# Expert products by plain float32 matmuls on column strips, with whole weight rows as chunks

**Trace summary.** How to read it: one execution, slowest core, us unless ns; L and a number is a source line. 1 busy time by engine, 2 the same in 40 slices (tenths; PEclk the granted TensorE clock), 3 DMA queues, 4 the chain that set the end, 5 groups by cost and what they waited for, 6 DMA issues and landing times.

```text
span 1806.7 us, 24212 instructions
## 1 busy us (share of the span) xinstructions
PE 1750.4 (97%) x8673; PEld 1232.6 (68%) x8673; DVE 1423.4 (79%) x1392; ACT 1120.3 (62%) x1198; POOL 377.7 (21%) x188
## 2 busy tenths in 40 slices
PE   6999999999999896999999999999999999999996
PEld 3767777778888785666666666666666666666664
DVE  3788445367775857989989989989989989989984
ACT  4533222266666544777777777777777777777773
POOL 1455212000000000023023033033033033033031
PEclk9999999999999998999999999999999999999998
DMA  9454734313221438999999999999999999999993
GB/s 329 161 198 149 259 104 160 94 65 93 85 70 34 152 135 281 366 379 378 387 380 377 385 379 377 384 379 379 381 379 381 380 374 384 382 377 383 382 373 112
DMA packets 267731, 506.14 MB, mean 280 GB/s; under 512 B 12125, under 2 KB 32949, under 8 KB 267673
## 3 DMA queue, kind: packets, MB, share of 16 engines
q1 hardware_dynamic: 259072, 484.74, 74.2%
q0 software_dynamic: 8000, 20.47, 4.3%
q10 hardware_dynamic: 600, 0.15, 0.0%
HBM read 485.90 MB, written 19.42 MB: 280 GB/s over the span
## 4 chain that ended last, share of the span: by engine, by line
PE 92%; DVE 3%; ACT 1%; POOL 1%; DMA 1%; issue 1%; SPq 0%; DVEq 0%; ACTq 0%; POOLq 0%
PE banks L1727 27%; PE banks L1728 27%; PE banks L1729 27%; PE banks L1957 2%; PE banks L1944 2%; PE banks L1868 2%; PE banks L1752 1%; PE banks L2106 1%; DMA raw<-in_w_ada 1%; PE banks L1906 0%; PE banks L2091 0%; PE banks L1771 0%; PE banks L2052 0%; POOL qk_swp L1634 0%; DVE var L1161 0%
## 5 line engine op out<-in xcount | busy, mean ns | idle before, releaser
L1598 DVE TENSOR_TENSOR w_lo<-raw_x,w_hi 128x2048 fp32r<-128x2048 f32 x192 | 437.6, 2286 | 63.3 <-ACT w_hi L1068 61.5
L1598 DVE TENSOR_TENSOR w_lo<-raw,w_hi 128x2048 fp32r<-128x2048 f32 x189 | 430.9, 2287 | 35.2 <-ACT w_hi L1068 31.5
L1068 ACT ACTIVATE w_hi<-raw 128x2048 fp32r<-128x2048 f32 x189 | 363.0, 1921 | 110.6 <-PE banks L1729 108.4
L1068 ACT ACTIVATE w_hi<-raw_x 128x2048 fp32r<-128x2048 f32 x192 | 368.2, 1918 | 83.2 <-PE banks L1729 81.9
L1727 PE MATMUL banks<-w_hi,xe_hi 128*80 128x512 f32 x1024 | 405.1, 396 | 0.9 <-DVE xe_lo L1552 0.9
L1728 PE MATMUL banks<-w_hi,xe_lo 128*80 128x512 f32 x1024 | 403.1, 394 | 0.0
L1729 PE MATMUL banks<-w_lo,xe_hi 128*80 128x512 f32 x1024 | 399.3, 390 | 0.0
L1703 POOL DMA_INDIRECT out<-yeg,idx_l x32 | 146.6, 4581 | 830.6 <-DVE yeg L1560 830.6
L1727 PE MATMUL banks<-w_hi,h_hi 128*128 128x512 f32 x560 | 225.6, 403 | 3.8 <-DVE w_lo L1090 2.9
L1729 PE MATMUL banks<-w_lo,h_hi 128*128 128x512 f32 x560 | 219.2, 391 | 0.0
L1728 PE MATMUL banks<-w_hi,h_lo 128*128 128x512 f32 x560 | 219.0, 391 | 0.0
(11 more groups left out here) (246 smaller groups left out, 2040.1 us busy)
## 6 DMA issues: line engine op xcount, KB each, us to landing
raw<-in_w_gate_e SPq DMA_DIRECT2D x80, 1024.0 KB, 7.1
raw_x<-in_w_down_e SPq DMA_DIRECT2D x80, 1024.0 KB, 7.7
raw<-in_w_up_e SPq DMA_DIRECT2D x64, 1024.0 KB, 7.2
raw_x<-in_w_up_e SPq DMA_DIRECT2D x64, 1024.0 KB, 7.0
raw_x<-in_w_gate_e SPq DMA_DIRECT2D x48, 1024.0 KB, 6.5
raw<-in_w_down_e SPq DMA_DIRECT2D x48, 1024.0 KB, 7.8
raw<-in_w_in SPq DMA_DIRECT2D x26, 1024.0 KB, 5.4
raw<-in_w_ada SPq DMA_DIRECT2D x22, 1024.0 KB, 7.4
```

Source lines behind the costliest of these rows:

```text
L1068: nc.scalar.activation(w_hi[:, j % NSPLIT], raw_slot(slot), ACT.Copy).then_inc(hi_done, 1)
L1598: nc.vector.tensor_tensor(w_lo[:, j % NSPLIT], raw_slot(EXPERT_SLOT[j % NRAWE]), w_hi[:, j % NSPLIT], ALU.subtract).then_inc(lo_done, 1)
```

**Timings so far.**

- median of 2 runs: 1810.24 us
- the profiled execution's own time: 1808.47 us
- its span: 1806.7 us
- TensorE busy: 1750.4 us (97%)
- VectorE busy: 1423.4 us (79%)
- ScalarE busy: 1120.3 us (62%)
- GpSimd busy: 377.7 us (21%)
- mean of HBM traffic over the span: 280 GB/s
- chain of waits: TensorE 92%

**Reference program.**

```python
def expert_choice_moe(h, w_router, w_gate, w_up, w_down):
    cap = max(1, EC_CAPACITY_FACTOR * N // N_EXPERTS)      
    aff = jax.nn.softmax((h @ w_router).astype(jnp.float32), axis=-1)
    gates, idx = lax.top_k(aff.transpose(0, 2, 1), cap)
    def one(hb, gb, ib):
        xe = hb[ib]
        hid = silu(einsum('ecd,edf->ecf', xe, w_gate)) * einsum('ecd,edf->ecf', xe, w_up)
        ye = einsum('ecf,efd->ecd', hid, w_down) * gb[..., None]
        return zeros_like(hb).at[ib.reshape(-1)].add(ye.reshape(-1, D))
...
x = x + gate2 * expert_choice_moe(h2, w_router, w_gate_e, w_up_e, w_down_e)
```

**Change tried.** The experts' weights and tokens are no longer split: each product is one float32 matmul on `raw` data. The output of a matmul goes to a strip of partitions, which is also a strip of the array's columns: latent tokens (64) use two strips of 64, with other weight columns in each, context tokens (16, padded with zeros to 32) four strips of 32. A chunk is now one whole row block of gate or up ([128, 2048]) or two of down ([128, 2, 1024]), so that the runs are 8 KB and 4 KB; twelve buffers hold them, and a buffer is free when TensorE has read it (`chunk_read`). Token and hidden transposes, the hidden product, the gates and the scatters follow the new layout: one latent scatter of 128 rows and four context scatters of 16 rows for each expert. The conversions of the first expert chunks leave the part before.

```diff
-EXPERT_SLOT = [2, 0, 1] + list(range(NRAW, NRAWE))
+ES = 16
+STRIP = 32
+COLS_X = CAP_L + STRIP
+PARTS = (2, 0, 1)
+EXPERT_SLOT = [2, 0, 1] + [NRAWE + i for i in range(4, 8)] + list(range(NRAW, NRAWE)) + [NRAWE + 2, NRAWE + 3]
+NEX = len(EXPERT_SLOT)
...
     def expert_source(e, i):
-        if i < 16:
-            w, fb, half = (w_gate, w_up)[i // 2 % 2], i // 4, i % 2
-            return w[e, :, half * CK:half * CK + CK, fb * CW:fb * CW + CW] if isinstance(e, int) else \
...
+        if i < ES:
+            w, k = (w_gate, w_up)[i // KT], i % KT
+            return w[e, :, k, :] if isinstance(e, int) else w[bass.ds(e, 1), :, k, :].rearrange("e p n -> p (e n)")
+        k = slice(2 * (i - ES), 2 * (i - ES) + 2)
+        return w_down[e, :, k, :] if isinstance(e, int) else w_down[bass.ds(e, 1), :, k, :].rearrange("e p k n -> p (e k) n")
...
             def expert_loads(e, last):
...
-                    sp.wait_ge(lo_done, e * EC + (NSP + i + 1))
-                    sp.dma_start(raw_slot(slot), src).then_inc(raw_in[slot], 16)
+                    sp.wait_ge(chunk_read, e * EC + (i + 1))
+                    sp.dma_start(expert_buffer(j % EC), src).then_inc(raw_in[EXPERT_SLOT[j % NEX]], 16)
...
+            def expert(e):
+                act.wait_ge(chunk_read, e * EC + KT)
+                for part in PARTS:
+                    nc.scalar.activation(sg[:, part, :], bank(part), ACT.Silu).then_inc(sg_ready, 1)
+                for n, part in enumerate(PARTS):
+                    act.wait_ge(ht_done, e * 3 + (n + 1))
...
+                    nc.scalar.activation(out, src, ACT.Copy).then_inc(ht_ready, 1)
...
-            def scatter(e, half):
+            def scatter(e):
+                pool.wait_ge(yeg_ready, 2 * e + 1)
...
+                pool.indirect_dma_start(y_half, bass.IndirectOffsetOnAxis(ap=idx_l[:, e:e + 1], axis=0), yeg_l[:, :], None,
+                                        compute_op=ALU.add).then_inc(yl_added, 16)
...
+                for i in range(4):
+                    pool.indirect_dma_start(y_quarter, bass.IndirectOffsetOnAxis(ap=idx_c[i][:, e:e + 1], axis=0),
+                                            yeg_c[STRIP * i:STRIP * i + CAP_C, :], None, compute_op=ALU.add).then_inc(yc_added, 16)
...
+            def in_strips(out, left, right, width, first, last, rows=STRIP):
+                for i in range(P // rows):
+                    done = nc.tensor.matmul(out[rows * i:rows * i + rows, 0:width], left(i), right(i), start=first, stop=last)
+                return done
+
+            def hidden_part(b, part, k, w):
+                if part == 2:
+                    return in_strips(bank(b + part), lambda i: xe[:, k, CAP_L:COLS_X], lambda i: w[:, CW * i:CW * i + CW], CW, k == 0, k == KT - 1)
+                return in_strips(bank(b + part), lambda i: xe[:, k, 0:CAP_L],
+                                 lambda i: w[:, CW * (2 * part + i):CW * (2 * part + i) + CW], CW, k == 0, k == KT - 1, CAP_L)
+
+            def down_tile(f, w):
+                in_strips(bank(6), lambda i: hT_l[:, f, :], lambda i: w[:, CW * i:CW * i + CW], CW, f == 0, f == FE // P - 1, CAP_L)
+                return in_strips(bank(7), lambda i: hT_c[:, f, :], lambda i: w[:, CW // 2 * i:CW // 2 * i + CW // 2],
+                                 CW // 2, f == 0, f == FE // P - 1)
...
             def expert(e, first, last_e):
...
-                        for k in range(CK):
...
-                            last = split3(ps, xe_hi[:, c], xe_lo[:, c], w_hi[:, s, k, :], w_lo[:, s, k, :], kk == 0, kk == KT - 1)
...
+                    if i < ES - 1:
+                        for part in PARTS:
+                            last = hidden_part(3 * (i // KT), part, i % KT, w)
+                        last.then_inc(chunk_read, 1)
...
+                    else:
+                        for k in range(2):
+                            last = down_tile(2 * (i - ES) + k, w[:, k, :])
+                        last.then_inc(chunk_read, 1)
```

More of the change, by code:

```diff
@@ L71 @@
 RAW_SLOT = [OWN_SLOT[n] if n in OWN_SLOT else (n - 2 if n > NRAW else n) % NRAW if n < 2 * FIRST_K else n % NRAW if n < 2 * FIRST_B else n % 2 for n in range(PRE)]
-EXPERT_SLOT = [2, 0, 1] + list(range(NRAW, NRAWE))
-RAW_BEFORE = [RAW_SLOT.count(s) for s in range(NRAWE)]
+NOWN = 8
+RAW_BEFORE = [RAW_SLOT.count(s) for s in range(NRAWE + NOWN)]
 def raw_before(n):
@@ L354, in trunk_program @@
     y_c = O_y.rearrange("b p d -> p b d")
-    y_half = [O_ys.rearrange("b t (s c) -> (b t s) c", c=CW), O_y.rearrange("b t (s c) -> (b t s) c", c=CW)]
+    y_half = O_ys.rearrange("b t (s c) -> (b t s) c", c=CW)
+    y_quarter = O_y.rearrange("b t (s c) -> (b t s) c", c=CW // 2)
     def tiles(d):
@@ L393, in trunk_program @@
     w_lo = place("w_lo", [P, NSPLIT, CK, CW], F32R)
-    raw_k = [place(f"raw_k{i}", [P, 2, CK, CW], offset=at[0] - (2 + NSPLIT * i) * 4 * CK * CW) for i in range(2)]
+    raw_k = [place(f"raw_k{i}", [P, 2, CK, CW], offset=at[0] - int(2 + NSPLIT * i) * 4 * CK * CW) for i in (0, 1, 0.5, 1.5)]
     MID = at[0]
@@ L490, in trunk_program @@
     affC = [place(f"affC{i}", [E, CTX]) for i in range(2)]
-    others = place("others", [CAP_L, E])
-    older = place("older", [CAP_L, E])
-    chosen = place("chosen", [CAP_L, E])
+    others = place("others", [P, E])
+    older = place("older", [P, E])
+    chosen = place("chosen", [P, E])
     assert at[0] <= KEEP + 4 * (5 * NT + 2 * NPAST) * P
     at[0] = KEEP + 4 * (5 * NT + 2 * NPAST) * P + 8 * D
-    gate_l = place("gate_l", [2 * E, CAP_L])
+    gate_l = place("gate_l", [2 * E, 2 * CAP_L])
     idx_ul = place("idx_ul", [2 * E, CAP_L], U32)
[L499 to L502, removed]
+    idx_fl = place("idx_fl", [2 * E, 2 * CAP_L])
+    gate_r = place("gate_r", [2 * E, 2 * CAP_L])
+    idx_rl = place("idx_rl", [2 * E, 2 * CAP_L])
+    gate_x = place("gate_x", [E, CAP_C])
+    gate_sx = place("gate_sx", [E, 4, STRIP])
     idx_ux = place("idx_ux", [E, CAP_C], U32)
@@ L510, in trunk_program @@
     shift_x = place("shift_x", [P, KT, CAP])
-    gate2 = place("gate2", [CAP, D])
-    yeg = place("yeg", [CAP, D])
+    gate2_l = place("gate2_l", [P, CW])
+    gate2_c = place("gate2_c", [P, CW // 2])
+    yeg_l = place("yeg_l", [P, CW])
+    yeg_c = place("yeg_c", [P, CW // 2])
+    xm = place("xm", [P, KT * CAP])
     assert at[0] <= LOW
     at[0] = KEEP
[L515 to L521, removed]
-    idx_g = place("idx_g", [CAP, E], U32)
[L523 to L526, removed]
+    xe = place("xe", [P, KT, COLS_X])
+    hT_l = place("hT_l", [P, FE // P, CAP_L])
+    hT_c = place("hT_c", [P, FE // P, STRIP])
+    sg = place("sg", [P, 3, CW])
+    hid = place("hid", [P, 3, CW])
+    idx_g = place("idx_g", [CAP, E], U32)
+    idx_l = place("idx_l", [P, E], U32)
+    idx_c = [place(f"idx_c{i}", [CAP_C, E], U32) for i in range(4)]
+    gate_l2 = place("gate_l2", [P, E])
+    gate_c4 = place("gate_c4", [P, E])
+    assert at[0] <= WORK - 512
     xg = place("xg", [CAP, D], offset=WORK)
@@ L544, in sems @@
             return [sem(n) for n in names.split()]
-        raw_in = [sem(f"raw_in{i}") for i in range(NRAWE + len(OWN_SLOT))]
+        raw_in = [sem(f"raw_in{i}") for i in range(NRAWE + NOWN)]
         hi_done, lo_done, chunk_read = sems("hi_done lo_done chunk_read")
@@ L591, in trunk_program @@
         lgb_ready, lge_ready, aff_ready, top_ready, idx_ready, idxg_ready = sems("lgb_ready lge_ready aff_ready top_ready idx_ready idxg_ready")
-        ampx_ready, xg_in, xt_done, xm_done, xs_done = sems("ampx_ready xg_in xt_done xm_done xs_done")
-        xeh_done, xe_ready, sg_ready, hid_ready, ht_done, hth_ready, ht_ready = sems("xeh_done xe_ready sg_ready hid_ready ht_done hth_ready ht_ready")
+        ampx_ready, xg_in, xt_done, xm_done = sems("ampx_ready xg_in xt_done xm_done")
+        xe_ready, sg_ready, up_done, hid_ready, ht_done, ht_ready = sems("xe_ready sg_ready up_done hid_ready ht_done ht_ready")
         yeg_ready, gate2_in = sems("yeg_ready gate2_in")
-        y_added = [sem(f"y_added{i}") for i in range(2)]
+        yl_added, yc_added = sems("yl_added yc_added")
         block = ctx.enter_context(nc.Block())
@@ L626, in token_bank, with expert_loaded @@
         def token_bank(e, half):
-            return 6 if isinstance(e, int) and e == 0 and half else 7
+            return (7, 6)[half] if isinstance(e, int) and e == 0 else (5, 3)[half]
+        def expert_loaded(e, i):
+            slot = EXPERT_SLOT[i % NEX]
+            return raw_in[slot], e * (16 * EC // NEX) + 16 * (RAW_BEFORE[slot] + i // NEX + 1)
         def wait_emptied(eng, step):
@@ L714, in _ @@
                 load_expert(i)
+            sp.wait_ge(p2_done, P2.index(("W", NT - 1, 0)) + 1)
+            for i in range(3, 7):
+                load_expert(i)
             for p, t in enumerate(ORDER):
[L716 to L719, removed]
                 sp.wait_ge(x2_ready, p + 1)
@@ L723, in _ @@
```

(184 more changed lines are left out.)

74 lines of the change are left out of this document (13 added, 61 removed).

**Predicted.** TensorE was taken to bound the experts, DMA close behind. 1.8 us less for each of 16 experts (29 us), about 6 gained at the start and 3 lost at the end: 32 us less, 1778 us, 80% range 1735 to 1835.

**After the run.** The edit cost 5.1% of the run time.

The changed kernel takes 1902.59 us (median of 2 runs, 1901.85 to 1903.33) against 1810.24 us: ratio 1.0508, 95% interval 1.0483 to 1.0533, slower by 5%. The forecast was 1778 us.

The account below looks back on a forecast made before the run.

Parts of the forecast that it names:

- TensorE bounds the experts: Experts' stage: TensorE never idle, 70.60 us of 70.60; ScalarE and VectorE lose the splitting, which alone brings nothing.
- A round of 512 columns takes 0.88 us, one of 256 columns 0.46: Expert matmuls: estimated round prices; gate and up 48 rounds, 42.2 us; down 16 of each, 21.4 us.
- The sum: One expert: 42.2 us gate and up, 21.4 down, about 2.5 transposes and waits; 1.8 us less, times 16: 29 us.
- A first round costs 1.00 us and a further one 0.85: Conditioning's four-strip matmuls in the kernel before: two rounds hold TensorE 1.85 us, one round 1.00 us.
- An expert takes 66.1 us against 67.9: Experts' stage: each of sixteen experts 1.8 us shorter, 29 us in all.
- the prediction's own figure for rounds at 0.85 us: Whole kernel: with rounds at 0.85 us it would fall to about 1750 us.
- DMA is close behind: Experts' weight loads: 25.17 MB at 381 GB/s would take 66.1 us an expert; twelve buffers and longer rows only help.
- The start gains about 6 us: Before the first expert matmul: more chunks loaded ahead, no split of tokens and weights first; about 6 us gained.
- The end loses about 3 us: After the last expert: four context scatters in a row cost about 3 us.
- The way to the other side: Experts: strips of 64 overlap less, or 256-column rounds take 0.85 us; expert 72 us, kernel about 1870; slower over 2%: 0.16.

**Why the prediction was wrong.**

**Main cause.** The kernel got slower because the new expert matmuls change between strips of 64 columns (latent tokens) and strips of 32 (context tokens) about twice in each of the 16 gate and up chunks and 16 down tiles of an expert. Call a round the matmuls that fill the array's columns once: two strips of 64 or four of 32. Each change costs about 0.145 us of TensorE's time: a down tile (one latent and one context round) took 1.58 us with the changes and 1.29 without, a chunk (two latent rounds and one context round) 2.86 and 2.575. The next weight loads begin 0.43 us ahead of their matmuls where the width stays, and only together with the first of them where it changes. With the latent tokens in four strips of 32 too, the kernel took 1761.2 us instead of 1902.6, 8.8 us less for each of 16 experts, and 2.7% less than the kernel before. With only the order turned round in every other chunk and tile, which halves the changes and leaves every matmul as it is, it took 1833.5 us, half of the way. (32 times 0.29 us would be 9.3 us for an expert. The last tile has one change and not two, and with one width TensorE waits 0.2 us for VectorE; the rest of the difference is not accounted for.)

The Trainium skill has a rule for such changes: in "TensorEngine Tiling (Array Packing)", Key Properties, it says that changing the tiling mode, not just the tile, drains TensorE. The traces here agree for the change between strips of 64 and of 32 columns, and put its price at 0.145 us, beside rounds of 0.86 and 0.43 us.

Point by point:

- *TensorE bounds the experts, and taking the split off ScalarE and VectorE brings nothing by itself*: as forecast. VectorE fell from 79% to 27% busy and ScalarE from 62% to 20%, and TensorE stayed busy for 1173.0 of 1174.1 us.
- *A round of 512 columns takes 0.88 us, one of 256 columns 0.46, times the number of rounds*: here the prediction failed. The sum took a round's price from conditioning matmuls, 32 columns wide, and had no term for what a change of width costs. With one width the rounds measured 0.86 and 0.43 us, so the prices were right to within a few hundredths; mixed, the pair of a down tile cost 1.58 us instead of 1.34, and the three rounds of a chunk 2.86 instead of 2.64.
- *A first round costs 1.00 us and a further one 0.85*: so the prediction read the conditioning in the kernel before, where one round held TensorE for 1.00 us and two for 1.85. The extra 0.15 us stood there with matmuls of 128 columns on both sides. It is as large as the 0.145 us of a change here, but the sum allowed only 0.03 us a round for it (0.88 for 0.85). In the experts two of the three rounds of a chunk, and both of a tile, stand before a change. No run shows that the two costs are one.
- *An expert takes 66.1 us against 67.9*: it took 73.4. With one width it took 64.6 us (1221.61 - 1157.01), less than the estimate; the prediction's own figure for rounds at 0.85 us, about 1750 us for the whole, is near the 1761.2 us of that kernel. The forecast was 32 us less than before, and the span grew by 94.8. Of these 127 us the experts make 116 (29 us less forecast, 86.8 more measured), the start 8 and the end 3.
- *DMA is close behind, and at 381 GB/s an expert's weights would take 66.1 us*: 381 GB/s was not the limit with the longer rows. The kernel with one width moved 405 GB/s from 1200 to 1300 us, and TensorE did not wait for it. Whether the rows of 2 KB of the kernel before would have capped there was not tried.
- *The start gains about 6 us*: it lost 1.9 us. Before, TensorE waited only 0.92 us for the split of the tokens, as 18 transposes of the identity, which fill the time there in both kernels, covered the rest; so there was no more than that to gain. After, the transposes of the first gathered tokens began 1.3 us later. From the first of the 18 to the first expert matmul it then took 3.7 us, at a granted clock of 0.61. In the kernel with one width it took 2.1 us at 1.00, and the first expert matmul started at 705.00 us, 0.25 us later than before. Why the gather landed later, and why the clock was lower in the profiled execution, is open.
- *The end loses about 3 us*: it lost 6.
- *The way to the other side: if strips of 64 overlap less well, or the eight weight loads hold a 256-column round at 0.85 us, an expert needs 72 us and the kernel 1870*: near in size by luck, as neither reason held. Strips of 64 overlap as well as strips of 32 (a second latent round adds 0.86 us), and the eight weight loads of a 256-column round add nothing to be seen (0.43 us with them, half of the 512-column round).

The losses at both ends, read from the timelines of the kernels. Before, at the gather and the first expert matmul, then from the last matmul on:

```profile
701.09 0.78 PE L2091 MATMUL banks<-ident_sb,xg 80*128 80x80 f32 x8 [0.36 <-DMA xg<-xn_scr,idx_g]
...
704.75 0.46 PE L1727 MATMUL banks<-w_hi,xe_hi 128*80 128x512 f32 x1 [0.92 <-DVE xe_lo L1552]
...
1792.07 0.69 DVE L1560 TENSOR_TENSOR yeg<-banks,gate 80x512 f32<-80x512 f32 x1 [6.70 <-PE banks L1729]
1793.03 1.43 POOL L1703 DMA_INDIRECT out<-yeg,idx_l x1 [4.74 <-DVE yeg L1560]
1794.76 1.31 POOL L1705 DMA_INDIRECT out<-yeg,idx_c x1 [0.30 <-issue]
```

After (the second fence is the stretch of the 18 transposes: busy us and records by engine, granted clock, DMA share, GB/s):

```profile
702.39 0.77 PE L2043 MATMUL banks<-ident_sb,xg 80*128 80x80 f32 x8 [1.90 <-DMA xg<-xn_scr,idx_g]
703.00 3.76 PE L1743 MATMUL banks<-ident_sb 128*128 128x128 f32 x18
...
1880.93 0.69 DVE L1534 TENSOR_TENSOR yeg_l<-banks,gate_l 128x512 f32<-128x512 f32 x1 [26.03 <-PE banks L2064]
...
1881.90 1.56 POOL L1654 DMA_INDIRECT out<-yeg_l,idx_l  x1 [65.02 <-DVE yeg_l L1534]
1883.76 1.30 POOL L1660 DMA_INDIRECT out<-yeg_c,idx_c  x1 [0.30 <-issue]
...
1888.56 1.29 POOL L1660 DMA_INDIRECT out<-yeg_c,idx_c  x1 [0.30 <-issue]
```

```profile
702.30:706.70 4.40, 4.31 (x29) 3.98 (x29) 1.88 (x4) 0.00 (x0) 0.92 (x1) 0.61 0.23 56
```

The last scatter is issued 7.6 us after VectorE starts the last products with the gates, instead of 2.7: three more context scatters at 1.6 us each. That is 4.9 of the 6 us at the end. They are issued one behind the other, and an expert in the middle hides them, but the last one cannot.

**What to carry to other kernels.**

When small matmuls are packed into strips of TensorE's columns, try giving all of them one width, if need be by cutting the wider ones: two halves of the tokens beside two blocks of weights filled the same rounds here. Where two widths must stay, group equal ones, even by turning the order round in every other step. A price read from back-to-back matmuls of one width holds only for such a run; a sum for mixed widths needs a term for the change, here 0.145 us, as large as a third of a 256-column round. If a short run of them in the trace costs more than its share of a long one, ask what the rest was paid for, and how often the new kernel will pay it. And work that follows the last matmul counts in full, however well it hides elsewhere.

**What the runs showed of the hardware.**

- A change between float32 matmuls of 64 and of 32 stationary columns cost about 0.145 us (0.29 us for the two of a tile or chunk), at a granted clock of 1.00. The weight loads behind it began with the first matmul of the new width; with one width they ran 0.43 us ahead. A change of operand, weight block or bank between matmuls of one width cost nothing that can be seen.
- A busy share does not show this cost: the profile gives TensorE as busy for 99.94 of 100 us between 1200 and 1300 us of the kernel after, though the changes took 8.8 of an expert's 73.4 us. Only the distance from start to start shows it.
- Four strips of 32 and two of 64 columns take the same time for a float32 round of 512 columns, 0.86 us, although the four read twice as many streams.
- With one width, the core loaded expert weights in rows of 8 and 4 KB, and its DMA moved 405 GB/s over 100 us, all queues together. The kernel before moved 381 GB/s among its experts and 382 early on, with rows of 2 KB; whether that was their limit was not tried.
